# A weight block's rows stored in DRAM in another order, and read back through a three-dimensional pattern

### What does this kernel compute?

```python
def trunk(x, c, ...):
    for l in range(DEPTH):                                   # DEPTH = 2
        sh1, sc1, gt1, sh2, sc2, gt2 = adaln(c, w_ada[l], b_ada[l])      # w_ada: 1024 x 6144
        h = rmsnorm(x, g_mix[l]) * (1 + sc1) + sh1
        out = even_mixer(h, ...) if l % 2 == 0 else odd_mixer(h, ...)    # w_in, w_out around each
        x = x + gt1 * out
        h = rmsnorm(x, g_ffn[l]) * (1 + sc2) + sh2
        f = jnp.square(jax.nn.relu(h @ w_ffn1[l])) @ w_ffn2[l]           # 1024 x 4096, 4096 x 1024
        x = x + gt2 * f
    return rmsnorm(x, g_final), ...
```

### What was edited?

The order of the 128 rows of a block in DRAM is changed, on the host, and the load reads them with a pattern of three dimensions, 16 x 8 x 2048 floats, that brings each row to the partition it had before. The row of partition 8i + j is now row i + 16j of the block (i from 0 to 15, j from 0 to 7). The pitch of 8448 bytes, the bytes read, the destination in SBUF, the number of DMAs, the waits and all that is computed are the same.

```diff
+ENGINES = 16
...
             def stream(lo, hi):
                 for n in range(lo, hi):
                     slot_free(n)
-                    sp.dma_start(raw[:, n % RING, :], I["stream"][n, :, 0:BLOCK]).then_inc(raw_full[n % RING], 16)
+                    order = I["stream"][n, :, :, 0:BLOCK].rearrange("j i c -> i j c")
+                    sp.dma_start(raw[:, n % RING, :], order).then_inc(raw_full[n % RING], 16)
...
             for half, landed in enumerate((raw_full[n % RING], late_second)):
                 cols = slice(half * D, (half + 1) * D)
-                sp.dma_start(raw[:, n % RING, cols], I["stream"][n, :, cols]).then_inc(landed, 16)
+                order = I["stream"][n, :, :, cols].rearrange("j i c -> i j c")
+                sp.dma_start(raw[:, n % RING, cols], order).then_inc(landed, 16)
...
-    ins = {"stream": [len(ORDER), P, PITCH], ...
+    ins = {"stream": [len(ORDER), P // ENGINES, ENGINES, PITCH], ...
...
-    stream = np.zeros((len(ORDER), P, PITCH), f32)
+    stream = np.zeros((len(ORDER), P // ENGINES, ENGINES, PITCH), f32)
     for n, name in enumerate(ORDER):
-        stream[n, :, 0:BLOCK] = weight_block(w, name)
+        stream[n, :, :, 0:BLOCK] = weight_block(w, name).reshape(ENGINES, P // ENGINES, BLOCK).transpose(1, 0, 2)
```

More of the change, by code:

```diff
@@ L1386, in build_program @@
     nc = bass.Bass("TRN2", target_bir_lowering=False)
-    ins = {"stream": [len(ORDER), P, PITCH], "early": [P, E_ALL], "x": [P, D], "x_halo": [HALO, D], "slot": [P, C_ALL],
+    ins = {"stream": [len(ORDER), P // ENGINES, ENGINES, PITCH], "early": [P, E_ALL], "x": [P, D], "x_halo": [HALO, D], "slot": [P, C_ALL],
            "rows": [1, 3, D], "hist": [LOADED, D],
```

### What does the profiler show before the change?

The page is one execution under the profiler, slowest core; times in us unless marked ns, Lnnn a source line. Parts: engine busy times, 40 slices in busy tenths (PEclk is TensorE's granted clock), DMA queues, the critical chain, the costliest instruction groups (busy, mean ns, idle before and its releaser), DMA issues.

```text
span 441.1 us, 7305 instructions; the slowest of 8 cores (439.2 to 441.1 us)
## 1 busy us (share of the span) xinstructions
PE 366.1 (83%) x2321; PEld 268.2 (61%) x2321; DVE 296.5 (67%) x413; ACT 243.1 (55%) x300; POOL 34.3 (8%) x90
## 2 busy tenths in 40 slices
PE   1384999987666999989999978957929999999992
PEld 0132679855435777768776355744617878878771
DVE  0426678775416887787886546756767789798854
ACT  1104572663306788787874235516335997888842
POOL 8630007300000000000000000000000000000000
PEclk9985999999956999999999758969986999999998
DMA  7999999999999999999999999999999999999981
GB/s 199 325 341 322 352 337 336 347 318 334 343 340 338 341 343 343 336 341 342 342 334 345 331 340 338 345 342 330 332 340 349 342 341 344 337 328 338 345 306 52
DMA packets 20847, 144.20 MB, mean 327 GB/s; under 512 B 2381, under 2 KB 2637, under 8 KB 3785
## 3 DMA queue, kind: packets, MB, share of 16 engines
q1 hardware_dynamic: 20442, 142.82, 95.7%
q0 software_dynamic: 224, 0.66, 0.4%
q10 hardware_dynamic: 144, 0.26, 0.2%
HBM read 142.54 MB, written 1.18 MB: 326 GB/s over the span
## 4 chain that ended last, share of the span: by engine, by line
DMA 84%; PE 6%; DVE 4%; issue 2%; SPq 2%; ACT 1%; DVEq 0%; ACTq 0%
DMA raw<-in_stream 84%; PE psum L611 4%; DVE w_lo L1033 2%; PE psum L626 1%; SPq L386 1%; ACT w_hi L814 1%; PE psum L534 0%; DVE h L1243 0%; SPq L392 0%; DVE xn L1178 0%; DVE ft_lo L1127 0%; PE psum L573 0%; ACT xn L1011 0%; ACT xn L1019 0%; DVE x L1143 0%
## 5 line engine op out<-in xcount | busy, mean ns | idle before, releaser
L1033 DVE TENSOR_TENSOR w_lo<-raw,w_hi 128x1024 fp32r<-128x1024 f32 x172 | 202.6, 1221 | 56.8 <-ACT w_hi L814 52.1
L814 ACT ACTIVATE w_hi<-raw 128x1024 fp32r<-128x1024 f32 x172 | 175.1, 1054 | 93.6 <-DMA raw<-in_stream 69.9
L611 PE MATMUL psum<-w_hi,h_hi 128*128 128x512 f32 x248 | 103.6, 418 | 28.4 <-DVE w_lo L1033 28.1
L611 PE MATMUL psum<-w_lo,h_hi 128*128 128x512 f32 x248 | 100.6, 405 | 0.0
L611 PE MATMUL psum<-w_hi,h_lo 128*128 128x512 f32 x248 | 100.3, 404 | 0.0
L534 PE MATMUL psum<-raw,cT 128*32 128x256 f32 x720 | 54.5, 443 | 28.8 <-DMA raw<-in_stream 28.8
L611 PEld LDWEIGHTS psum<-w_hi,h_hi 128*128 128x128 f32 x248 | 49.1, 198 | 47.8 <-issue 38.0
L534 PEld LDWEIGHTS psum<-raw,cT 128*32 128x32 f32 x720 | 23.7, 121 | 55.4 <-issue 47.1
L611 PEld LDWEIGHTS psum<-w_hi,h_lo 128*128 128x128 f32 x248 | 48.8, 197 | 11.0
L611 PEld LDWEIGHTS psum<-w_lo,h_hi 128*128 128x128 f32 x248 | 49.1, 198 | 9.7
L611 PE MATMUL psum<-w_hi,ft_hi 128*128 128x512 f32 x96 | 38.7, 403 | 3.5 <-DVE w_lo L1033 3.5
(11 more groups left out here) (137 smaller groups left out, 270.6 us busy)
## 6 DMA issues: line engine op xcount, KB each, us to landing
raw<-in_stream SPq DMA_DIRECT2D x133, 1024.0 KB, 9.3
raw<-in_stream SPq DMA_DIRECT2D x2, 512.0 KB, 8.8
x<-in_x SPq DMA_DIRECT2D x1, 512.0 KB, 8.9
ws_t<-in_ws_t SPq DMA_DIRECT2D x1, 512.0 KB, 26.7
w_pool<-in_w_pool SPq DMA_DIRECT2D x1, 256.0 KB, 23.1
out_y<-xn SPq DMA_DIRECT2D x1, 256.0 KB, 2.4
out_y<-xn ACTq DMA_DIRECT2D x1, 256.0 KB, 2.7
slot<-in_slot SPq DMA_DIRECT2D x1, 197.0 KB, 34.2
```

Source lines behind the costliest of these rows:

```text
L611: mm = nc.tensor.matmul(out[:, b, :], act[a][:, k0 + kk, :], w[c][:, piece * BANK:(piece + 1) * BANK], start=(first and kk == 0 and i == 0 ...
L814: sc.activation(w_hi[:, (2 * s + half) % HALVES, :], raw[:, n % RING, half * D:(half + 1) * D], ACT.Copy)\
L1033: dv.tensor_tensor(w_lo[:, buf, :], raw[:, n % RING, half * D:(half + 1) * D], w_hi[:, buf, :].bitcast(F32), ALU.subtract).then_inc(lo_rea ...
```

### How long did it take before?

| what | value |
|---|---|
| median of 3 runs | 442.92 us (442.26 to 443.07) |
| the profiled execution, span of its slowest core | 441.1 us (439.2 to 441.1 over the 8 cores) |
| median span of the cores of die 0, of die 1 | 440.2 us, 439.3 us |
| PE busy | 366.1 us, 83% |
| VectorE busy | 296.5 us, 67% |
| ScalarE busy | 243.1 us, 55% |
| DMA moved by this core | 144.20 MB in 20847 packets, mean 327 GB/s |
| of these by the queue with the blocks | 142.82 MB, 95.7% of 16 engines' span |

### What did the forecast say?

The prediction took the DMA stream of weight blocks to bound the kernel: 442.9 us before, less 1.4 us from neighbouring reads disturbing each other less, gives 441.5 us, with a range of 436.5 to 448 us.

### Did it help?

Slower: a run takes 39.2% more time than it did.

The changed kernel takes 618.4 us (median of 4, 611.4 to 621.6) against 442.6 us before: 1.392 times as long, 95% interval 1.383 to 1.401. The ratio leaves out the slowest of the four executions, 621.6 us, which is the profiled one and lies 1.7% above the fastest. The cores no longer end together: in the profiled execution they span 544.0 to 620.1 us, where the kernel before had 439.2 to 441.1 us.

A forecast was written before the change was run, and what follows sets the result against it.

The forecast's parts named there:

- The stream of blocks sets the time, and the other engines follow.: Whole kernel: weight-block DMA sets the time, one block per 3.1 us, chain of waits 84% DMA; other engines follow.
- The change moves no byte, packet or wait and "can only alter how quickly memory answers": Block loads: traffic and compute instructions stay; only memory's answer time can change, as simultaneous reads now lie in neighbouring rows.
- About 418 us scale with the time of a block.: Block stream: all but some 8 us of start and 15 us at the end scales; 1% of rate is 4.2 us.
- At most 3% is open, since the best slices of the span were that much faster, and neighbouring reads bring a tenth of it, 1.4 us.: Block stream: best slices show at most 3% (12 us) open; less disturbance between neighbouring reads gains a tenth, taken as 1.4 us.
- The strongest way to the slower side: Block loads: clustered reads queue at one part of memory, block 1.5% longer, kernel 449 us; slower by over 0.2%: chance 0.35.
- If the engines' own rate holds 340 GB/s, nothing changes.: DMA engines: if their own rate is the limit, the kernel stays at 442.9 us; within 0.2%: chance 0.27.
- SyncE's issue does not end last.: SyncE's queue: the third dimension may lengthen its issue, which has 3.1 us per block and does not end last.

### Why was the prediction wrong?

The main cause of the 1.39 times is the form of the new pattern, which names 16 first where 128 was; the order of the rows in DRAM has no part in it that can be measured. With the new pattern's form and every row left in its old place but for a few KB of padding, the kernel took 622.6 us, against 618.4 us with the rows moved and 442.6 us before. With loads alone and all arithmetic left out, the old load ran at 343 GB/s and the new one at 224 GB/s. How the form does it is in part inferred: it deals a load's rows to the sixteen DMA engines in another way, so that their writes meet on the ways into SBUF (a way is what a group of partitions shares for the writes that reach it). Runs with eight engines show that such meetings cost this much; with sixteen it is the best reading of the runs, and not shown by itself.

- *The stream of blocks sets the time, and the other engines follow.* Right. The chain of waits was 84% DMA before and 92% after, and the DMA engines stayed busy while the rate fell from 341 to 242 GB/s in the same stretch.
- *The change moves no byte, packet or wait and "can only alter how quickly memory answers".* This is the step that failed. Bytes and packets did stay, 20,847 and 20,846 packets. But the pattern names 16 first where it named 128, and by all the runs this settles which engine takes which rows, and with them which partitions. The median 8 KB packet went from 309 to 556 ns, the mean over all cores from 385 to 540 ns. A three-dimensional pattern with 128 outermost took 453.5 us, so it is not the dimension; and plain loads of 64 partitions, in the old order, took 643.3 us against 466.8 us for their control with half the columns and all 128 partitions, so it needs no new pattern at all.
- *That the engines write to SBUF at all was never weighed.* The prediction had the reads that run at one time move next to each other, which already supposes another deal, but did not ask where the same deal puts the writes. Eight engines with reads of one form moved 213 GB/s into partitions 4 apart, 101 into partitions 8 apart and 54 into neighbouring ones. With one engine on a way a packet takes 309 ns, the figure of the undisturbed packets before the change. When each engine was given five neighbouring partitions and not four, the rate fell from 213 to 137 GB/s. By this reading the new pattern gives each engine eight neighbours, and groups of four share a way. Which engine takes which partition is inferred from these rates; no record in the trace names the engine.
- *About 418 us scale with the time of a block.* Right, and enough for the result once the rate is known: 418 x 341 / 242 = 589 us, with the other 25 us 614 us, against 618.4 measured.
- *At most 3% is open, since the best slices of the span were that much faster, and neighbouring reads bring a tenth of it, 1.4 us.* The sum is off by a little: a tenth of its 12 us is 1.2 us. The gain was not seen. It would lie far inside what separates two runs of these kernels (611 to 630 us), and where seven of each eight rows were loaded, the kernel that read neighbours took 554.2 us and the one that did not 542.6 us. Whether it exists where the packets are not slow is open.
- *The strongest way to the slower side is that reads queue at the same part of memory, worth 1.5%.* The sign was the right one to fear, but the mechanism was another and the size was 29 times too small (6 us against 176). Its 449 us lay outside the range stated, which ended at 448.
- *If the engines' own rate holds 340 GB/s, nothing changes.* It does not hold it: sixteen engines at 8192 bytes in 309 ns would bring 16 x 26.5 = 424 GB/s. And the form costs time whatever holds that rate.
- *SyncE's issue does not end last.* Right: the first block's issue grew from 0.42 to 0.66 us, far below the 4.4 us that a block now takes.

The open part is at sixteen engines. With loads alone, sixteen engines that wrote partitions 7 apart moved 210 GB/s, hardly more than the 203 GB/s of partitions 8 apart, though by the count of ways most of them should have had one to themselves. Cutting loads of the new form to seven of each eight rows, so that the engines wrote partitions 7 apart, left 234 GB/s with the old order of the rows and 231 GB/s with the new one. And every kind of block load that was given sixteen engines with another outermost dimension than 128 had slow packets, so that no run shows one of them at full rate where the writes do not meet. How much of the changed kernel's loss comes from two engines on one way at a time, and how much from something else that such loads share, is open.

The Trainium skill bears on two steps of this, how many engines a load gets and where their writes land. DMA: Bandwidth & Descriptors of the Trainium skill, section Why a DMA increments its semaphore by 16 and not by 1, has the number of engines follow from the outermost dimensions of both patterns; by that rule 16 and 128 still give sixteen engines, and the DMA engines' busy share of 1.02 after the change agrees; 8 outermost gives eight, and the share of 0.51 in those loads agrees. The same page of the Trainium skill, section The descriptor swizzle, says that a load to 128 partitions gives each engine partitions that all lie on one port; SBUF — State Buffer of the Trainium skill, section Door 1: The DMA port swizzle, puts four neighbours, and the four that lie 32 further, on one port. By that map the partitions 4, 8 and 1 apart reach 8, 4 and 2 ports, and 213, 101 and 54 GB/s agree. The same section of the Trainium skill says that partitions 0 to 63 reach no more ports than 0 to 31, and the 643.3 us with two loads of 64 partitions agree with that as well. The sixteen partitions 7 apart reach 14 ports by that map and those 8 apart reach 8, yet the rates were 210 and 203 GB/s: here the count and the measurement differ, and the measurement decides.

### What carries over to other kernels?

The outermost dimension of a DMA's pattern, on the DRAM side too, can settle how a load runs. Here large loads with all 128 partitions outermost on both sides took 442.6 to 466.8 us for the whole kernel, and those with 16 outermost on the DRAM side 618 to 623 us. So keep 128 outermost, and if another order in DRAM is wanted, see first whether the packet time stays. A packet time that moves as a whole (a median of 309 to 556 ns) at the same count and size of packets, under a DMA share that was 1.00 already, does not say by itself whether memory or the way into SBUF is slow; compare it with a run that has the new form and the old addresses before reasoning about memory. When an effect is blamed on where data lie, ask also how it gets there.

### What did the runs show that the prediction had not expected?

- An engine with a way into SBUF to itself moves 8192 bytes in 309 ns (26.5 GB/s). Two on one way take 649 ns each and four take 1208 ns, as worked out from eight engines on partitions 4, 8 and 1 apart: one way gives 8192 x 2 / 649 = 25 to 8192 x 4 / 1208 = 27 GB/s.
- Two plain loads of 64 partitions, one behind the other, are no substitute for one of 128: 643.3 us against 442.6 us, though together they cover the same partitions.
- Eight loads of 16 rows for each block are bounded by SyncE, at 0.63 and 0.70 us a load in the stretch looked at, 722.6 and 721.4 us in all, with the DMA engines busy for only 0.68 and 0.69 of the time from 180 to 240 us.
- The cores of the slow kernels no longer end together: in one execution of the changed kernel one core ended after 544.0 us and another after 620.1 us, with the same program and the same bytes to load.
